# Norm weights loaded with the identity, a third tile transposed by TensorE, and Toeplitz blocks spread by ScalarE, in a hybrid decoder layer

### What is the reference?

```python
h = x + concat(conv_out, gm_out) @ w_out       # then cross-attention, SwiGLU, a last RMSNorm
hn = rmsnorm(x, norm_mix_g)                    # rows of 1024, float32
z = hn @ w_in + b_in                           # 1024 -> 2048
za, zg, zu, zv = split(z, 4)                   # 512 columns each
a = za * sigmoid(zg)                           # GLU
conv_out = silu(layernorm(causal_depthwise_conv(a, conv_w, conv_b)))   # width 31
gm_out = gelu(zu) * (tril(W_s) @ layernorm(gelu(zv)) + b_s)            # chunks of 128
```

### What was edited?

The broadcast load of the norm weights is gone. One load brings the identity and the 1024 weights as 8 rows of 128; VectorE splits the weights into three bf16 parts, and TensorE spreads their sum over 128 partitions with one-hot rows of the identity. The statistics of rows 0 and 1 are finished one by one, and rows 2 and 3 are scaled ahead of the copies of the rows before them. SyncE's queue starts rows 4 and 5 when the second quarter of the GLU weights has landed, and rows 6 and 7 when the third has. TensorE runs 24, 30 and 36 extra identity matmuls ahead of the transposes of rows 1, 2 and 3. Rows 8 to 11 are transposed by TensorE inside GLU tile 1, and only rows 12 to 15 by DMA. ScalarE, not VectorE, spreads the Toeplitz blocks 0 and 2, in GLU tiles 2 and 3. The halo's statistics move ahead of GLU tile 1, the masking of `wst` into tile 2, and the mask is loaded once instead of eight times. ScalarE runs one square of a constant before any row has landed.

```diff
+    sp.dma_start(out=k.idg[:], in_=k.idg_d).then_inc(k.ld_idg, 16)
     rows(0)
     rows(1)
-    sp.dma_start(out=k.gb1[:], in_=k.g_mix_d.partition_broadcast(128)).then_inc(k.ld_gb1, 16)
     rows(2)
     rows(3)
     sp.dma_start(out=k.vec[:], in_=k.vec_d).then_inc(k.ld_vec, 16)
+    sp.wait_ge(k.ld_win["q1"], 16)
     rows(4)
     rows(5)
-    sp.wait_ge(k.ld_win["q1"], 16)
+    sp.wait_ge(k.ld_win["q2"], 16)
     rows(6)
     rows(7)
-    for g in range(8, NSUB):
+    for g in range(12, NSUB):
         sp.wait_ge(k.hs.sem, k.hs.count(0, g))
-        sp.dma_start_transpose(out=k.hnT1[:, :, g * 128:(g + 1) * 128], in_=rows1(k, g)[:]).then_inc(k.tr_x[g - 8], 16)
+        sp.dma_start_transpose(out=k.hnT1[:, :, g * 128:(g + 1) * 128], in_=rows1(k, g)[:]).then_inc(k.tr_x[g - 12], 16)
...
-    for i in range(4):
-        pool.wait_ge(k.tr_x[i], 16)
-    pool.dma_start(out=k.w_uv[:, 4:8, :], in_=w_in_v[:, 4:8, 1024:2048]).then_inc(k.ld_win["uv1"], 16)
-    pool.wait_ge(k.tbd.sem, k.tbd.count(0, 3))
-    pool.dma_start(out=k.tc[:, 0], in_=k.tz_d[:, 2]).then_inc(k.ld_tz[1], 16)
     pool.wait_ge(k.rstd.sem, k.rstd.count("halo"))
-    pool.wait_ge(k.ld_gb1, 16)
+    pool.wait_ge(k.hs.sem, k.hs.count(0, 0))
     i = pool.tensor_scalar(out=k.xhalo[0:32, :], in0=k.xhalo[0:32, :], scalar1=k.stath[0:32, 8:9], scalar2=None, op0=ALU.mult)
     i.then_inc(k.hsx.sem, k.hsx.hit("scaled"))
     pool.wait_ge(k.hsx.sem, k.hsx.count("scaled"))
     i = pool.tensor_tensor(out=k.hsh[0:32, :], in0=k.xhalo[0:32, :], in1=k.gb1[0:32, :], op=ALU.mult)
     i.then_inc(k.hsx.sem, k.hsx.hit("gained"))
-    for i in range(4, 8):
-        pool.wait_ge(k.tr_x[i], 16)
-    pool.dma_start(out=k.w_uv[:, 0:4, :], in_=w_in_v[:, 0:4, 1024:2048]).then_inc(k.ld_win["uv0"], 16)
+    for g in range(8, 12):
+        b, n = k.r1.find("A1", g)
+        pool.wait_ge(b.full, n + 1)
+    pool.dma_start(out=k.w_uv[:, 4:8, :], in_=w_in_v[:, 4:8, 1024:2048]).then_inc(k.ld_win["uv1"], 16)
     pool.wait_ge(k.hs.sem, k.hs.count(0, NSUB - 1))
     pool.wait_ge(k.hsx.sem, k.hsx.count("gained"))
     pool.memset(k.tbd_t[2][:].rearrange("p r c t -> p (r c t)").bitcast(F32), 0.0).then_inc(k.zero.sem, k.zero.hit(2))
+    pool.wait_ge(k.tbda.sem, k.tbda.count(0, 3))
+    pool.dma_start(out=k.tc[:, 0], in_=k.tz_d[:, 2]).then_inc(k.ld_tz[1], 16)
+    for i in range(4):
+        pool.wait_ge(k.tr_x[i], 16)
+    pool.dma_start(out=k.w_uv[:, 0:4, :], in_=w_in_v[:, 0:4, 1024:2048]).then_inc(k.ld_win["uv0"], 16)
     pool.wait_ge(k.tbd.sem, k.tbd.count(1, 3))
...
-    def A1(t, s):
+    def A1(t, s, idle=0):
         g = 4 * t + s
+        b, n = k.r1.take("A1", g)
+        if n:
+            pe.wait_ge(b.out, n)
+        for _ in range(idle):
+            pe.matmul(b.f32(128), lhsT=k.identb[:], rhs=k.identb[:], start=True, stop=True)
         pe.wait_ge(k.hs.sem, k.hs.count(0, g))
-        transposes(k.r1, ("A1", g), rows(rows1(k, g)))
+        pv = b.b16()
+        src = rows(rows1(k, g))
+        for c in range(8):
+            i = pe.transpose(out=pv[:, c * 128:(c + 1) * 128], in_=src[c], identity=k.identb[:])
+        i.then_inc(b.full, 1)
...
-    pe.wait_ge(k.ld_ident, 16)
+    pe.wait_ge(k.idb.sem, k.idb.count())
+    pe.wait_ge(k.gsplit.sem, k.gsplit.count(2))
+    for hf in range(2):
+        b, n = k.r1.take("gain", hf)
+        for j in range(4):
+            sel = k.identb[0:8, 4 * hf + j:4 * hf + j + 1].broadcast_to([8, 128])
+            for m in range(3):
+                i = pe.matmul(b.t[:, j * 128:(j + 1) * 128], lhsT=sel, rhs=k.g8b[m][0:8, :], start=(m == 0), stop=(m == 2))
+        i.then_inc(b.full, 1)
     for s in range(4):
-        A1(0, s)
+        A1(0, s, (0, 24, 30, 36)[s])
     for t in range(NT1):
         for s in range(4):
-            if t < 2:
+            if t < 3:
                 made(k.r1, "A1", 4 * t + s)
             else:
-                pe.wait_ge(k.tr_x[4 * t + s - 8], 16)
+                pe.wait_ge(k.tr_x[s], 16)
         if t == 0:
             glu_first()
         for c in range(3 if t == 0 else 0, 4):
             glu_value(t, c)
             if t == 0:
                 A1(1, 3)
+            if t == 1 and c in (1, 2):
+                A1(2, 2 * c - 2)
+                A1(2, 2 * c - 1)
...
-        pe.wait_ge(k.tbd.sem, k.tbd.count(ch, 3))
+        if ch in (0, 2):
+            pe.wait_ge(k.tbda.sem, k.tbda.count(ch, 3))
+        else:
+            pe.wait_ge(k.tbd.sem, k.tbd.count(ch, 3))
...
+    def spread(ch, q):
+        if k.tbda.n:
+            act.wait_ge(k.tbda.sem, k.tbda.n)
+        t0 = 32 * (q % 2)
+        i = act.activation(out=k.tbd_t[ch][32 * q:32 * q + 32, :, :, t0:t0 + 32], in_=k.tc[32 * q:32 * q + 32, 0, :, :, :],
+                           func=AF.Copy)
+        i.then_inc(k.tbda.sem, k.tbda.hit(ch, q))
+    act.wait_ge(k.one.sem, k.one.count())
+    i = act.activation(out=k.junk1[:, 0:1], in_=k.stath[:, 0:1], func=AF.Square)
+    i.then_inc(k.stat.sem, k.stat.hit("table"))
     square1(0)
+    finish(0, 0, 1)
     square1(1)
-    finish(0, 0, 2)
+    finish(0, 1, 2)
     square1(2)
     finish(0, 2, 3)
     square1(3)
...
+    act.wait_ge(k.ld_xh, 16)
+    act.wait_ge(k.stat.sem, k.stat.n)
+    i = act.activation(out=k.junk1[0:32, :], in_=k.xhalo[0:32, :], func=AF.Square, accum_out=k.stath[0:32, 0:1])
+    i.then_inc(k.stat.sem, k.stat.hit("halo"))
     finish(0, 8, 12)
+    finish_h(0, 1, "halo", 32)
     for c in range(4):
         sigmoid(1, c)
         square1(12 + c)
     finish(0, 12, 16)
-    act.wait_ge(k.ld_xh, 16)
-    act.wait_ge(k.stat.sem, k.stat.n)
-    i = act.activation(out=k.junk1[0:32, :], in_=k.xhalo[0:32, :], func=AF.Square, accum_out=k.stath[0:32, 0:1])
-    i.then_inc(k.stat.sem, k.stat.hit("halo"))
-    finish_h(0, 1, "halo", 32)
...
+            if t == 2:
+                if c == 0:
+                    act.wait_ge(k.ld_tz[0], 16)
+                    act.wait_ge(k.zero.sem, k.zero.count(0))
+                for q in ((0,), (1, 2), (3,), ())[c]:
+                    spread(0, q)
+            else:
+                if c == 0:
+                    act.wait_ge(k.ld_tz[1], 16)
+                    act.wait_ge(k.zero.sem, k.zero.count(2))
+                spread(2, c)
...
-    dve.wait_ge(k.ld_gb1, 16)
+    i = dve.memset(k.stath[:, 0:1], 1.0)
+    i.then_inc(k.one.sem, k.one.hit())
+    dve.wait_ge(k.ld_idg, 16)
+    i = dve.tensor_copy(out=k.identb[:], in_=k.idg[:, 0:128])
+    i.then_inc(k.idb.sem, k.idb.hit())
+    for m in range(3):
+        src = k.idg[0:8, 128:256] if m == 0 else k.g8r[m - 1][0:8, :]
+        if m > 0:
+            dve.wait_ge(k.gsplit.sem, k.gsplit.count("rest", m))
+        i = dve.tensor_copy(out=k.g8b[m][0:8, :], in_=src)
+        i.then_inc(k.gsplit.sem, k.gsplit.hit(m))
+        if m < 2:
+            dve.wait_ge(k.gsplit.sem, k.gsplit.count(m))
+            i = dve.tensor_tensor(out=k.g8r[m][0:8, :], in0=src, in1=k.g8b[m][0:8, :], op=ALU.subtract)
+            i.then_inc(k.gsplit.sem, k.gsplit.hit("rest", m + 1))
+    for hf in range(2):
+        b = full(k.r1, "gain", hf)
+        i = dve.tensor_copy(out=k.gb1[:, hf * 512:(hf + 1) * 512], in_=b.f32())
+        i.then_inc(b.out, 1)
+    for hf in range(2):
+        out(k.r1, "gain", hf)
     def scaled1(g):
-        dve.wait_ge(k.rstd.sem, k.rstd.count(0, g + 1 if g in (2, 3, 6, 7) else g // 2 * 2 + 2 if g < 8 else g // 4 * 4 + 4))
+        dve.wait_ge(k.rstd.sem, k.rstd.count(0, g + 1 if g in (0, 1, 2, 3, 6, 7) else g // 2 * 2 + 2 if g < 8 else g // 4 * 4 + 4))
...
     scaled1(0)
     scaled1(1)
     transposed1(0)
+    scaled1(2)
     transposed1(1)
-    scaled1(2)
+    scaled1(3)
     transposed1(2)
-    scaled1(3)
     transposed1(3)
...
+            if t == 1 and c >= 2:
+                transposed1(4 + 2 * c)
+                transposed1(5 + 2 * c)
             glu(t, c)
-            if t == 1 and c == 3:
-                dve.wait_ge(k.ld_tz[0], 16)
-                dve.wait_ge(k.zero.sem, k.zero.count(0))
-                expand(0)
             if t == 2 and c == 1:
                 halo_transposed()
+                dve.wait_ge(k.ld_wst, 16)
+                dve.wait_ge(k.ld_mask, 16)
+                i = dve.tensor_tensor(out=k.wsT_t[:], in0=k.wst_f[:], in1=k.mask_f[:].unsqueeze(1).broadcast_to([128, 8, 128]),
+                                      op=ALU.mult)
+                i.then_inc(k.wsT.sem, k.wsT.hit())
+                dve.wait_ge(k.ld_tz[0], 16)
                 dve.wait_ge(k.zero.sem, k.zero.count(1))
                 expand(1)
-            if t == 1 and c == 2:
-                dve.wait_ge(k.ld_wst, 16)
-                dve.wait_ge(k.ld_mask, 16)
-                i = dve.tensor_tensor(out=k.wsT_t[:], in0=k.wst_f[:], in1=k.mask_f[:], op=ALU.mult)
-                i.then_inc(k.wsT.sem, k.wsT.hit())
             if t == 2 and c == 2:
                 halo_glu()
-            if t == 3 and c == 0:
-                dve.wait_ge(k.ld_tz[1], 16)
-                dve.wait_ge(k.zero.sem, k.zero.count(2))
```

(32 more changed lines are left out.)

### What does the profiler show before the change?

How to read it: one execution, slowest core, us unless ns; L and a number is a source line. 1 busy time by engine, 2 the same in 40 slices (tenths; PEclk the granted TensorE clock), 3 DMA queues, 4 the chain that set the end, 5 groups by cost and what they waited for, 6 DMA issues and landing times.

```text
span 858.8 us, 12508 instructions; the slowest of 8 cores (844.9 to 858.8 us)
## 1 busy us (share of the span) xinstructions
PE 801.3 (93%) x4119; PEld 383.5 (45%) x4192; DVE 440.6 (51%) x675; ACT 292.7 (34%) x575; POOL 86.7 (10%) x100
## 2 busy tenths in 40 slices
PE   1869889999999979999999999999999999999996
PEld 1424464444466434444444444444444444444443
DVE  2487476788746746676633323333233333325447
ACT  3482166567863534443111111111111111134444
POOL 6004232462000010000100001000010000000000
PEclk9998879999999989999999999999999999999999
DMA  9999933009792797454790008500085000002114
GB/s 193 287 214 156 211 62 66 1 2 194 135 168 44 130 158 126 79 111 78 116 162 1 1 1 122 99 1 1 1 123 99 1 0 1 1 1 98 50 73 172
DMA packets 86303, 75.98 MB, mean 88 GB/s; under 512 B 60928, under 2 KB 69376, under 8 KB 86112
## 3 DMA queue, kind: packets, MB, share of 16 engines
q0 software_dynamic: 21440, 42.11, 28.1%
q1 hardware_dynamic: 64800, 33.06, 17.9%
HBM read 82.01 MB, written 8.39 MB: 105 GB/s over the span
## 4 chain that ended last, share of the span: by engine, by line
PE 83%; DMA 8%; issue 3%; DVE 3%; ACT 2%; SPq 1%; POOL 1%; DVEq 0%; ACTq 0%; POOLq 0%
PE psA L601 40%; PE psB L601 39%; DMA sb_w_glu<-w_in 2%; DMA sb_hnT<-sb_hs 2%; DMA sb_h<-x 1%; DMA sb_win<-sb_aTT 1%; SPq L375 1%; PE psA L837 1%; PE psB L837 1%; ACT sb_junk L959 1%; PE psA L734 0%; PE psB L734 0%; PE psA L864 0%; DVE sb_ytmp L1421 0%; PE psB L864 0%
## 5 line engine op out<-in xcount | busy, mean ns | idle before, releaser
L1504 DVE TENSOR_TENSOR sb_h<-psB,sb_h 128x512 f32<-128x512 f32 x111 | 75.8, 690 | 63.9 <-PE psB L601 63.9
L959 ACT ACTIVATE sb_junk<-sb_h 128x1024 bf16<-128x1024 f32 x63 | 66.5, 1055 | 73.1 <-DVE sb_h L1504 53.6
L1637 DVE TENSOR_TENSOR sb_hmid<-psA,sb_sg 128x512 bf16<-128x512 f32 x45 | 31.1, 691 | 116.0 <-PE psA L601 106.3
L1207 ACT ACTIVATE sb_sg<-psB 128x512 f32<-128x512 f32 x44 | 26.3, 597 | 174.0 <-PE psB L601 168.8
L601 PE MATMUL psB<-sb_wd,sb_hmid 128*128 128x512 bf16 x353 | 85.0, 379 | 0.3
L601 PE MATMUL psA<-sb_hnT,sb_wu 128*128 128x512 bf16 x354 | 84.4, 379 | 0.4
L1207 ACT ACTIVATE sb_sg<-psA 128x512 f32<-128x512 f32 x44 | 26.2, 597 | 170.3 <-PE psA L601 170.3
L601 PE MATMUL psA<-sb_hnT,sb_wg 128*128 128x512 bf16 x346 | 82.3, 379 | 1.5 <-DMA sb_hnT<-sb_hs 1.1
L601 PE MATMUL psA<-sb_wd,sb_hmid 128*128 128x512 bf16 x339 | 82.3, 379 | 1.4 <-DVE sb_hmid L1637 1.1
L1637 DVE TENSOR_TENSOR sb_hmid<-psB,sb_sg 128x512 bf16<-128x512 f32 x43 | 29.7, 691 | 104.4 <-PE psB L601 101.2
L601 PE MATMUL psB<-sb_hnT,sb_wg 128*128 128x512 bf16 x344 | 82.4, 379 | 0.4
(11 more groups left out here) (192 smaller groups left out, 945.1 us busy)
## 6 DMA issues: line engine op xcount, KB each, us to landing
out<-sb_yb SPq DMA_DIRECT2D x15, 512.0 KB, 2.6
sb_h<-x SPq DMA_DIRECT2D x8, 512.0 KB, 12.8
sb_h<-x POOLq DMA_DIRECT2D x8, 512.0 KB, 37.1
sb_wg<-ffn_w_gate_up POOLq DMA_DIRECT2D x2, 1536.0 KB, 14.4
sb_wu<-ffn_w_gate_up POOLq DMA_DIRECT2D x2, 1536.0 KB, 22.1
sb_wd<-ffn_w_down POOLq DMA_DIRECT2D x2, 1536.0 KB, 28.7
sb_w_glu<-w_in POOLq DMA_DIRECT2D x4, 512.0 KB, 23.1
sb_w_uv<-w_in POOLq DMA_DIRECT2D x2, 1024.0 KB, 10.5
```

The source lines that it names most:

```text
L959: i = act.activation(out=junk[:], in_=k.h[:, g, :], func=AF.Square, accum_out=k.stat_t[:, si, g:g + 1])
L1207: act.activation(out=k.sgb[m % 2][:], in_=b.f32(), func=AF.Silu).then_inc(b.out, 1)
L1504: i = dve.tensor_tensor(out=k.h[:, g, hf * 512:(hf + 1) * 512], in0=b.f32(), in1=k.h[:, g, hf * 512:(hf + 1) * 512], op=ALU.add)
L1637: dve.tensor_tensor(out=k.hmid[i % 2][:, c, :], in0=b.f32(), in1=k.sgb[m % 2][:], op=ALU.mult).then_inc(b.out, 1)
```

### How long did it take before?

| what | value |
|---|---|
| median of 3 runs | 872.62 us (856.83 to 930.05) |
| profiled execution | 859.84 us |
| its span, slowest core | 858.8 us (cores 844.9 to 858.8) |
| TensorE matmul busy | 801.3 us, 93% |
| VectorE, ScalarE busy | 440.6 us, 292.7 us |
| chain that ended last | TensorE 83%, DMA 8%, issue 3%, VectorE 3%, ScalarE 2% |

### What did the forecast say?

The bound was taken to be the first 100 us, in which TensorE waits for transfers. Terms of 4 + 2.3 + 5, some 11.5 us off the profiled 859.84 us, gave about 848 us, range 838 to 864 us.

### Did it help?

Change in run time: +1.7%.

The changed kernel took 875.88 us (median of 4 runs, 865.65 to 879.40), the kernel before 865.63 us (4 runs, 856.83 to 930.05); the ratio is 1.0166, 95% interval 1.0117 to 1.0215. In some executions the cores of a pair or of a die ran part of the time at a lower granted clock and took longer; the ratios leave most of these out, but two of the three executions of the changed kernel that this one compares had such a pair. Repeated beside 16 runs of the kernel before, the changed kernel took 1.0061 times its time, 1.0039 to 1.0082 (last experiment): about 0.6% slower, not 1.4% faster.

A forecast was written before the change was run, and what follows sets the result against it.

The forecast's parts named there:

- Row 3 and the first GLU matmul come 4 us earlier.: At the start: with the norm-weight broadcast out of x's queue, row 3 and the first GLU matmul come 4 us earlier.
- 20 matmuls no longer at half speed, 2.3 us.: First GLU matmuls: fillers keep TensorE running, so some 20 matmuls avoid half speed, saving about 2.3 us.
- The third tile's wait goes, net 5 us.: Third tile: the 6.03 us DMA wait and about 1.5 us of slow matmuls go, four transpose sets come; net 5 us.
- the 6.03 us: TensorE's profiled idle time, by 64.56 us, for the transposing DMA of the third tile; forecast to go.
- the rival: GLU to convolution: rows 8 to 11 unscaled at their transposes, spreading delays sigmoids and windows; about 877 us, chance 0.06.
- Spreading costs 2.1 us a copy, off the path.: ScalarE, tiles 2 and 3: eight spreading copies of 2.1 us, 17 us in all, while that engine is mostly idle.
- The 4.24 us for the windows stay, as they hang on the last GLU tile.: Ahead of the convolution: TensorE's 4.24 us wait for the windows should stay, as it hangs on the last GLU tile.
- The slower way that was named.: GLU to convolution: rows 8 to 11 unscaled, 17 us of spreading pushes sigmoids and windows onto the path; 877 us, chance 0.06.

The follow-up runs named there:

- last experiment: The changed kernel, unaltered, run once more beside the kernel before on the same chip: 863.63 us (7 runs), ratio 1.0061 (1.0039 to 1.0082).
- two other variants that kept the rows held: Changed kernel with Toeplitz block 2 spread after the last sigmoid, 864.28 us; changed kernel with block 0 spread by VectorE again, 863.86 us.

### Why was the prediction wrong?

The forecast was 848 us, 1.4% less than the profiled 859.84 us, within 838 to 864. The kernel became slower: 1.0166 times the time before in the first comparison, 1.0061 (1.0039 to 1.0082) when repeated. The stages of that repeat, as medians over the cores, show the loss complete at the convolution, which starts at 105.6 us instead of 99.2. As means over the cores, tile 1 starts 4.4 us later (the forecast: 6.3 us earlier), the stretch from there to the last GLU matmul is 0.8 us shorter (5 us shorter), and the wait for the windows is 2.9 us longer (unchanged).

**The main cause** is that transfers on the path were put later while TensorE's start was made earlier. Rows 4 and 5 of x are issued only when the second weight quarter has landed, and TensorE needs them before GLU tile 1: it waits 3.0 to 6.2 us for row 4, and that tile starts at 47.0 us instead of 43.1. With these rows issued at once, and nothing else altered, it starts at 44.0 us, and the kernel takes 859.95 us, 1.0029 times the time before (0.9988 to 1.0070), where two other variants that kept the rows held took 864.28 and 863.86 us on the same chip. The rest is the windows that the convolution reads: the load of the second gMLP half waits in GpSimd's queue for ScalarE's spreading of block 0, some 4 us longer than for the transposing DMAs that it waited for before; the load of block 2 goes out beside it, and the windows come behind both. TensorE waits 7.1 us ahead of the convolution instead of 4.1. With that load moved behind the windows as well, it waits 1.3 us, the convolution starts at 95.6 us, and the ratio is 0.9969 (0.9933 to 1.0005). Both of these intervals reach 1: with the two costs undone the kernel is not shown to differ from the one before, and the forecast 1.4% less lies outside of both.

Step by step:

- *Row 3 and the first GLU matmul come 4 us earlier.* The failed step. The first matmul came 3.1 us earlier on core 0, 1.4 us in the median over the cores, as four cores had started at 21 to 23 us before; row 3 landed 0.6 us earlier in the median. But above all the step took that start for the path. Behind it stands the last quarter of the GLU weights, which before the change landed at 33.9 us in the median, 0.1 to 1.3 us before TensorE's first matmul on it: the 4 us, and the 2.3 us of the next step, had about half a microsecond of room. With rows 4 and 5 issued at once that quarter still landed at 34.0 us, TensorE waited 1.3 to 3.6 us for it, and tile 1 started at 44.0 us. With the rows held the quarter landed at 28.4 us, but row 4 landed 4.6 us later than before, and TensorE waited for that. The held rows were in the diff, and the forecast gave them no term.
- *20 matmuls no longer at half speed, 2.3 us.* Right in size where it happened, on five of the eight cores of the repeat: there the first 20 GLU matmuls took 4.3 us instead of the 5.6 to 7.0 of before; on the other three they still took 6.0. It did not reach tile 1: on core 0 of the first execution TensorE then waited 5.28 us for row 4, and the 8 matmuls behind it were near half speed (3.34 us). Without the filler matmuls tile 1 started at 47.6 us, within the spread of 47.0 to 47.6 of the changed kernel's two profiles. That variant ended some 3 us later than the changed kernel; most of this is unexplained, so what the fillers are worth at the end stays open.
- *The third tile's wait goes, net 5 us.* The wait did go, but the size was wrong. From tile 1's start to the GLU's end a core took 52.5 us before and 51.7 after, as the median of this length over the cores: 0.8 us, and some 2 us on core 0, from which the 6.03 us were read. TensorE met rows 8 to 11 before they were scaled and waited 1.35 and 1.45 us for them and 0.82 us for their copies on core 0, and the clock fell again: 16 matmuls took 4.87 us instead of 3.6. The sum had left these waits to the rival.
- *A gap that nothing used.* The forecast has no term for it: with four transposing DMAs fewer, the DMA share on core 0 fell from 1.03 to 0.37 between 45 and 65 us. But the load that could have used the gap was issued at about 84 us.
- *Spreading costs 2.1 us a copy, off the path.* 1.91 us each, and its delay of the sigmoids is off the path: with block 2 spread after the last sigmoid the ratio was 1.0071 (1.0042 to 1.0099). What was missed is a queue: GpSimd waits for block 0's copies before it issues two loads, and the second of them goes out at 84.3 us in the median instead of 79.7. With block 0 on VectorE the convolution follows the load of the gMLP half by 17.7 to 20.4 us, as before the change (17.5 to 20.3), instead of 19.3 to 23.6.
- *The 4.24 us for the windows stay, as they hang on the last GLU tile.* They hang on the load ahead of them in the queue: with that load moved behind them, the wait fell from 7.2 to 1.3 us. The convolution started 17.5 to 24.6 us after that load was issued in every kernel that had it in front. So time gained in the GLU reaches the convolution only as far as this load goes out earlier too: with rows 4 and 5 issued at once it went out at 81.1 us instead of 84.3, and the convolution started 2.7 us earlier.
- *The slower way that was named.* It was that rows 8 to 11 are not scaled when TensorE comes to them, and that 17 us of spreading push sigmoids and windows onto the path, to about 877 us. Half of it happened: the waits for rows 8 to 11. The sigmoids did not push the windows. That the first comparison's median, 875.88 us, lies near 877 is chance: the repeat took 863.63 us.

### What carries over to other kernels?

Follow each wait of the stage to the transfer that ends it, and ask which transfer ends the next one: an earlier first matmul is worth nothing if the stage ends with the last weights or the last row to land. Compare when a transfer lands with when it is first used: here half a microsecond lay between, and that bounds what an earlier start can give. Before pricing a wait as fixed, look at what stands ahead of its transfer in the queue; here moving one load behind the transfers that TensorE waits for brought the convolution 7.3 us forward, of which about 5 us reached the end. When a copy moves to another engine, look at who waits for its semaphore on the old and on the new one, queues included.

### What did the runs show of the hardware?

Cores run at a third clock, in pairs. Cores 5 and 6 of the first execution of the changed kernel, from 45 to 100 us (columns: window, its length, TensorE busy, granted clock, DMA share, GB/s):

```profile
core 5: us, PE busy (x), PEclk, DMA share, GB/s
...
45.00:100.00 55.00, 51.61 (x296) 0.81 0.63 115
```

```profile
45.00:100.00 55.00, 49.80 (x320) 0.97 0.68 128
```

A granted clock of 0.81 lies between the levels of 1.2 and 2.4 GHz; matmuls of 512 columns took 0.27 us in it instead of 0.22. Core 5 had computed from 36.41 us with gaps of at most 0.2 us when its matmuls lengthened near 45 us. The Trainium skill (TensorE: Matmul & The Clock Gate, Part 1) states a limit of 13/16 of the clock that takes a whole die. The figure agrees with 0.81; that it takes a whole die does not agree here, since cores 6 and 7 of the same die kept 0.980 and 0.985 over the span, where cores 4 and 5 had 0.956 and 0.953. Of 16 executions of the kernel before on one chip, eight had exactly one such pair (0.954 to 0.960 over the span) and two a whole die lower (0.866 to 0.965).

VectorE's scaling slows while GpSimd works in SBUF. Repeated changed kernel, core 7, GpSimd's scaling of the halo, then VectorE's scaling of rows 8 to 11 and of two later rows (two rows in a line; at 70.98 us GpSimd is idle):

```profile
54.58 3.46 POOL L509 TENSOR_SCALAR sb_xhalo<-sb_xhalo,sb_stath 32x1024 f32<-32x1024 f32 x1 [38.87 <-ACT sb_stath L1012]
58.20 2.34 POOL L512 TENSOR_TENSOR sb_hsh<-sb_xhalo,sb_gb 32x1024 bf16<-32x1024 f32 x1 [0.15 <-POOL sb_xhalo L509]
```

```profile
54.04 3.34 DVE L1373 SCALAR_TENSOR_TENSOR sb_hs1w<-sb_h,sb_rstd,sb_gb 128x1024 bf16<-128x1024 f32 x2 [4.43 <-ACT sb_rstd L1003]
...
58.78 4.03 DVE L1373 SCALAR_TENSOR_TENSOR sb_hs1w<-sb_h,sb_rstd,sb_gb 128x1024 bf16<-128x1024 f32 x2
...
70.98 2.48 DVE L1373 SCALAR_TENSOR_TENSOR sb_hs1w<-sb_h,sb_rstd,sb_gb 128x1024 bf16<-128x1024 f32 x2 [0.32 <-ACT sb_rstd L1003]
```

Beside GpSimd two rows take 0.86 and 1.55 us more than the 2.48 us without it, just where TensorE waits for those rows; the change had moved the halo's scaling there. The Trainium skill (SBUF — State Buffer, Who interferes with whom) states that a VectorE instruction with two SBUF inputs contends with a GpSimd instruction that reads SBUF; the trace agrees. How much of the third tile's waits would go without it was not tried.
